# Expert blocks of a two-layer mixture of experts: gate and up as one series of 256 columns, down weights in 16 KB rows, the hidden block turned by VectorE

## The edit

Gate and up are multiplied in one series: each matmul has 256 moving columns, 128 of gate and 128 of up, into one bank, and it starts when both chunks are there. VectorE writes the product in an order by which its own transpose of 32 x 32 blocks gives the input of down, whose rows are loaded as four neighbouring rows (16 KB) a partition instead of four rows of 4 KB that are 128 rows apart. The transpose on TensorE and ScalarE's copy of its result are gone. The dispatch stands ahead of both halves of the combine; the first half stands ahead of down, the second behind it, and the second half uses bank 1 in place of bank 7. ScalarE's copy of the result waits for the second half.

```diff
+        PART_BANKS = [bank[4:], [bank[1]] + bank[4:7]]
@@ TensorE
-                    pe.wait_ge(s["part_added"], n * KD + 4 * half + 8)
+                    pe.wait_ge(s["part_added"], n * KD + 8 + 3 * half)
...
-                        wg, wu, wd = chunk(cs[0], KD, HID), chunk(cs[1], KD, HID), chunk(cs[2], 4, D)
+                        first = cs[0] % RING
+                        gate_up = ring[:, first * SLOT:(first + 2) * SLOT].rearrange("p (w k c) -> p w k c", w=2, k=KD)
+                        wd = chunk(cs[2], 4, D)
...
                             expert_loaded(0)
+                            expert_loaded(1)
...
-                            four_lanes(bank[0], xe, wg, KD, P).then_inc(s["gate_full"], 1)
-                            combine(n, 0)
-                            expert_loaded(1)
-                            four_lanes(bank[1], xe, wu, KD, P).then_inc(s["up_full"], 1)
+                            four_lanes(bank[0], xe, lambda k, m: gate_up[:, :, k, m * P:(m + 1) * P], KD) \
+                                .then_inc(s["gate_up_full"], 1)
...
                             dispatch(bank[3], ...)
+                            combine(n, 0)
+                            expert_loaded(2)
                             pe.wait_ge(s["hid_ready"], n + 1)
-                            pe.transpose(bank[0][:, 0:P], hid, ident).then_inc(s["hidt_full"], 1)
+                            pe.wait_ge(s["y_taken"], n + 1)
+                            four_lanes(bank[2], hid_t.rearrange("p (k s) -> p k s", k=4),
+                                       lambda k, m: wd[:, k, 256 * m:256 * m + 256], 4).then_inc(s["y_full"], 1)
                             combine(n, 1)
-                            expert_loaded(2)
-                            pe.wait_ge(s["hidt_taken"], n + 1)
-                            pe.wait_ge(s["y_taken"], n + 1)
-                            four_lanes(bank[2], hid_t.rearrange("p (k s) -> p k s", k=4), wd, 4, 256).then_inc(s["y_full"], 1)
@@ VectorE
-                    add_parts(n, 0)
                     dv.wait_ge(s["gate_taken"], n + 1)
-                    dv.wait_ge(s["up_full"], n + 1)
-                    tt(hid, silu_g, bank[1][:, 0:P], ALU.mult).then_inc(s["hid_ready"], 1)
+                    by_row = lambda a: a.rearrange("p (q k) -> p q k", k=4)
+                    tt(hid.rearrange("p (k q) -> p q k", k=4), by_row(silu_g), by_row(bank[0][:, P:2 * P]), ALU.mult) \
+                        .then_inc(s["hid_made"], 1)
+                    dv.wait_ge(s["hid_made"], n + 1)
+                    dv.transpose(hid_t, hid).then_inc(s["hid_ready"], 1)
                     place_tokens(n + AHEAD, (n % 8) * width)
+                    add_parts(n, 0)
                     add_parts(n, 1)
@@ ScalarE
-                    ac.wait_ge(s["hidt_full"], n + 1)
-                    act(hid_t, bank[0][:, 0:P], ACT.Copy).then_inc(s["hidt_taken"], 1)
...
                     ac.wait_ge(s["y_full"], n + 1)
+                    ac.wait_ge(s["part_full"], n * KD + KD)
                     act(y_sb, bank[2][:, 0:256], ACT.Copy).then_inc(s["y_taken"], 1)
@@ SyncE
-                      w["expert_w_down"][layer].rearrange("e (k p) n -> e p k n", p=P)]
+                      w["expert_w_down"][layer].rearrange("e (p k) n -> e p k n", p=P)]
-                finished = [sem(f"{k}{layer}") for k in ("gate_full", "up_full", "y_full")]
+                finished = [sem(f"{k}{layer}") for k in ("gate_up_full", "gate_up_full", "y_full")]
```

More of the change, by code:

```diff
@@ L503, in moe @@
                 s = {k: sem(f"{k}{layer}") for k in ("disp_ready", "xq_full", "xq_taken", "xe_taken", "hq_ready",
-                                                      "gate_full", "up_full", "hid_ready", "hidt_full", "hidt_taken", "y_full",
+                                                      "gate_up_full", "hid_ready", "y_full",
                                                       "y_taken", "comb_ready", "part_full", "part_added")}
@@ L529, in combine @@
                         pe.wait_ge(s["y_taken"], n + 1)
-                    pe.wait_ge(s["part_added"], n * KD + 4 * half + 8)
+                    pe.wait_ge(s["part_added"], n * KD + 8 + 3 * half)
                     for j in range(4):
-                        pe.matmul(bank[4 + j][:, 0:ntok], y_sb[32 * j:32 * j + 32, half * P:(half + 1) * P],
+                        pe.matmul(PART_BANKS[half][j][:, 0:ntok], y_sb[32 * j:32 * j + 32, half * P:(half + 1) * P],
                                   comb_t[32 * j:32 * j + 32, 0:ntok], start=True, stop=True, tile_position=(32 * j, 0)) \
@@ L554, in expert_loaded, with four_lanes @@
                                 pe.wait_ge(slot_loaded[cs[i] % RING], pair * 16 + 16 * (cs[i] // RING + 1))
-                            def four_lanes(b, lhs, rhs, nk, width):
+                            def four_lanes(b, lhs, rhs, nk):
                                 for k in range(nk):
                                     for m in range(4):
-                                        last = pe.matmul(b[32 * m:32 * m + 32, 0:width], lhs[:, k, :],
-                                                         rhs[:, k, m * width:(m + 1) * width],
+                                        last = pe.matmul(b[32 * m:32 * m + 32, 0:256], lhs[:, k, :], rhs(k, m),
                                                          start=(k == 0), stop=(k == nk - 1), tile_position=(0, 32 * m))
@@ L1228, in moe @@
                 dv.sem_inc(sem(f"placed{layer}"), 1)
-                s = {k: sem(f"{k}{layer}") for k in ("disp_ready", "gate_taken", "up_full", "hid_ready", "part_full",
+                s = {k: sem(f"{k}{layer}") for k in ("disp_ready", "gate_taken", "hid_made", "hid_ready", "part_full",
                                                       "part_added")}
@@ L1271, in add_parts @@
                         a_ = acc[:, 2 * j + half, 0:ntok]
-                        tt(a_, a_, bank[4 + j][:, 0:ntok], ALU.add).then_inc(s["part_added"], 1)
+                        tt(a_, a_, PART_BANKS[half][j][:, 0:ntok], ALU.add).then_inc(s["part_added"], 1)
                 if prepare:
@@ L1277, in moe @@
                 with dv.Fori(0, total) as n:
+                    dv.wait_ge(s["gate_taken"], n + 1)
+                    by_row = lambda a: a.rearrange("p (q k) -> p q k", k=4)
[3 more added lines that the diff above has]
+                    dv.transpose(hid_t, hid).then_inc(s["hid_ready"], 1)
+                    place_tokens(n + AHEAD, (n % 8) * width)
                     add_parts(n, 0)
-                    dv.wait_ge(s["gate_taken"], n + 1)
-                    dv.wait_ge(s["up_full"], n + 1)
-                    tt(hid, silu_g, bank[1][:, 0:P], ALU.mult).then_inc(s["hid_ready"], 1)
-                    place_tokens(n + AHEAD, (n % 8) * width)
                     add_parts(n, 1)
@@ L1967, in moe @@
                     take_turned(pieces[2][-1])
-                s = {k: sem(f"{k}{layer}") for k in ("xq_full", "xq_taken", "xe_taken", "hq_ready", "gate_full",
-                                                      "gate_taken", "hidt_full", "hidt_taken", "y_full", "y_taken")}
+                s = {k: sem(f"{k}{layer}") for k in ("xq_full", "xq_taken", "xe_taken", "hq_ready", "gate_up_full",
+                                                      "gate_taken", "part_full", "y_full", "y_taken")}
                 def take_quarter(n, b, at):
@@ L1996, in moe @@
                 with ac.Fori(0, total) as n:
-                    ac.wait_ge(s["gate_full"], n + 1)
+                    ac.wait_ge(s["gate_up_full"], n + 1)
                     act(silu_g, bank[0][:, 0:P], ACT.Silu).then_inc(s["gate_taken"], 1)
                     take_quarter(n + 4, bank[3], ((n + 4) % 8) * 256)
-                    ac.wait_ge(s["hidt_full"], n + 1)
-                    act(hid_t, bank[0][:, 0:P], ACT.Copy).then_inc(s["hidt_taken"], 1)
                     take_xe(n + 1, (n + 1) % 8 // 4, (n + 1) % 4)
@@ L2332, in _ @@
             done = po.value_load(cum[0:1, NE - 1:NE], min_val=1, max_val=MOST)
-            po.wait_ge(sem("gate_full1"), done)
-            po.wait_ge(sem("up_full1"), done)
+            po.wait_ge(sem("gate_up_full1"), done)
             po.wait_ge(sem("angle_done"), 3)
```

## The computation

```python
def run(args):                       # one block of tokens of one of the 32 experts
    xb, e = args                     # w_gate, w_up: 1024 x 512, w_down: 512 x 1024
    return (jax.nn.silu(xb @ w_gate[e]) * (xb @ w_up[e])) @ w_down[e]
ys = lax.map(run, (xs, block_e)).reshape(cap, d)
return jnp.zeros((n + 1, d), x.dtype).at[slot_tok].add(ys * slot_w[:, None])[:n]   # combine
```

## Where the time went without the edit

| | before |
|---|---|
| median of 3 runs | 2045.91 us |
| span of the profiled execution | 2049.3 us (its own time is not among the three) |
| PE busy | 1836.0 us, 90% |
| DVE, ACT, POOL busy | 933.9, 570.7, 566.1 us |
| DMA | 574.34 MB in 133956 packets, mean 280 GB/s |
| chain that ended last | PE 68%, DMA 20% (`ring<-in_expert_w_down` alone 16%), DVE 7% |
| L560, the expert matmuls | 13600 instructions, 528.1 us busy |

### Its profile

One profiled execution on the slowest core, in us unless ns is written; L12 is line 12 of the kernel. 1 busy time (PEld: TensorE's weight loads), 2 busy tenths in 40 slices (PEclk: granted clock), 3 DMA queues, 4 the chain that ended last, 5 costly groups with the idle time before them and its releaser, 6 DMA issues.

```text
span 2049.3 us, 55951 instructions
## 1 busy us (share of the span) xinstructions
PE 1836.0 (90%) x22953; PEld 1314.2 (64%) x22954; DVE 933.9 (46%) x2187; ACT 570.7 (28%) x1184; POOL 566.1 (28%) x431
## 2 busy tenths in 40 slices
PE   7999989999999997898989986666668999999998
PEld 4544466666666665654676764554547677788887
DVE  3897165555555555445344432222226995210001
ACT  2002144334343334114443432222223314210000
POOL 0000026666666662001023432222239000100000
PEclk9999989999999999999989999888888999999999
DMA  9844266889999999822069999999997356343320
GB/s 366 329 173 164 69 252 284 340 357 422 420 422 421 420 422 400 322 102 72 7 236 410 402 419 424 420 423 421 422 414 258 123 178 234 124 162 113 136 103 21
DMA packets 133956, 574.34 MB, mean 280 GB/s; under 512 B 4976, under 2 KB 10224, under 8 KB 117360
## 3 DMA queue, kind: packets, MB, share of 16 engines
q1 hardware_dynamic: 133296, 570.72, 70.5%
q10 hardware_dynamic: 576, 2.43, 0.3%
HBM read 572.08 MB, written 1.05 MB: 280 GB/s over the span
## 4 chain that ended last, share of the span: by engine, by line
PE 68%; DMA 20%; DVE 7%; issue 2%; SPq 2%; ACT 2%; DVEq 0%
PE bank L352 24%; PE bank L560 17%; DMA ring<-in_expert_w_down 16%; PE bank L532 6%; PE bank L511 6%; PE bank L984 4%; DVE b L1044 2%; PE bank L611 2%; PE bank L900 1%; ACT b L1860 1%; DMA ring<-in_conv_w_in 1%; PE bank L423 1%; DMA ring<-in_expert_w_up 1%; DMA ring<-in_attn_w_in 1%; DVE b L1666 1%
## 5 line engine op out<-in xcount | busy, mean ns | idle before, releaser
L560 PE MATMUL bank<-ring,b 128*32 128x128 f32 (+1 forms) x13600 | 528.1, 308 | 120.9 <-issue 50.3
L560 PEld LDWEIGHTS bank<-ring,b 128*32 128x32 f32 x13600 | 400.6, 115 | 304.0 <-issue 212.5
L1044 DVE TENSOR_TENSOR h_t<-h_t,bank 128x512 f32<-128x512 f32 (+1 forms) x696 | 350.8, 566 | 494.7 <-PE bank L532 494.6
L1860 ACT ACTIVATE b<-bank 128x128 f32<-128x128 f32 (+4 forms) x549 | 192.7, 377 | 1165.6 <-PE bank L352 393.7
L352 PE MATMUL bank<-h_t,ring 128*128 128x256 f32 (+1 forms) x1600 | 424.4, 428 | 3.8 <-ACT h_t L1860 2.5
L352 PEld LDWEIGHTS bank<-h_t,ring 128*128 128x128 f32 x1600 | 307.9, 193 | 114.3 <-issue 76.0
L2308 POOL TENSOR_SCALAR b<-b 128x1024 f32<-128x1024 f32 (+1 forms) x85 | 195.2, 2297 | 57.0 <-POOL b L2316 33.6
L2316 POOL TENSOR_TENSOR b<-b 128x512 f32<-128x512 f32 (+1 forms) x85 | 89.2, 1049 | 433.4 <-PE bank L532 433.4
L532 PE MATMUL bank<-b 32*128 32x512 f32 (+1 forms) x1392 | 172.0, 565 | 5.4 <-DVE h_t L1044 4.7
L2311 POOL TENSOR_TENSOR b<-b,b 128x1024 f32<-128x1024 f32 (+1 forms) x85 | 161.4, 1899 | 7.1
L1860 ACT ACT_TABLE_LOAD x109 | 139.8, 1283 | 6.7 <-DMA con<-in_consts 4.8
(11 more groups left out here) (299 smaller groups left out, 1526.8 us busy)
## 6 DMA issues: line engine op xcount, KB each, us to landing
ring<-in_expert_w_gate SPq DMA_DIRECT2D x64, 2048.0 KB, 13.2
ring<-in_expert_w_up SPq DMA_DIRECT2D x64, 2048.0 KB, 15.5
ring<-in_expert_w_down SPq DMA_DIRECT2D x64, 2048.0 KB, 15.6
ring<-in_ada_w SPq DMA_DIRECT2D x24, 2048.0 KB, 15.5
ring<-in_w_mod SPq DMA_DIRECT2D x12, 2048.0 KB, 8.6
ring<-in_w_in SPq DMA_DIRECT2D x6, 2048.0 KB, 11.2
ring<-in_w_ffn_gate SPq DMA_DIRECT2D x5, 2048.0 KB, 7.8
ring<-in_w_ffn_up SPq DMA_DIRECT2D x5, 2048.0 KB, 7.8
```

The costliest lines, as they stand in the source:

```text
L560: last = pe.matmul(b[32 * m:32 * m + 32, 0:width], lhs[:, k, :], rhs[:, k, m * width:(m + 1) * width], start=(k == 0), stop=(k == nk - 1), ...
L1044: return dv.tensor_tensor(o, a, b, op)
L1860: return ac.activation(o, i, f, **kw)
```

## Expected

TensorE and transfers were both taken to bound layer 0, transfers layer 1. Layer 0 blocks 10, layer 1 transfers 16 and its PE-bound first 100 us 1, less 1 at the last expert: 26 us, so 2020 us, range 2006 to 2036.

## On the chip

New time over old: 1.0211, so slower.

The changed kernel took 2091.22 us (median of 4 runs, 2086.57 to 2093.49), the kernel before 2047.05 us beside it: a ratio of 1.0211, 95% interval 1.0196 to 1.0226. It is 44 us slower where 27 us less were forecast; the interval leaves open whether that is more than 2%. The profiled execution took 2086.57 us, the lowest of the four, with a span of 2084.6; the profiled execution before had a span of 2049.3.

What follows compares the result with a forecast made beforehand.

Steps and rivals of the forecast that it cites:

- TensorE's transpose (0.20 us): Layer 0 block: dropping this transpose saves 609.87 - 609.67 = 0.20 us; about 48 blocks save 10 us.
- the product and VectorE's transpose hide behind dispatch and the first combine, so the new period is 9.72: Layer 0 block: 1.2 to 1.8 us with hand-overs hide behind about 3 us; period 9.72 us, from 9.92.
- 1 us, at the last expert: Last expert gives 1 us back, as gate waits for up and a half combine stands behind down.
- 0.65 us an expert: Down's load with 16 KB rows: 4.76 us in place of 5.4, so an expert takes 14.3 in place of 14.9.
- 16 us in layer 1: Layer 1 transfers: some 24 of the 30 experts loaded in the loop are transfer-bound, together saving 16 us.
- the number of experts that gain: Layer 1: some 24 of the 30 experts loaded in the loop are transfer-bound.
- one slice of 441 GB/s: A 7.675 us transfer slice holding only gate and up shows 441 GB/s, so one of their chunks takes 4.76 us.
- The forecast's way to slower (2070 us): Layer 0: down waits 0.7 us a block, its rate stays, 48 blocks lose 24 us; slower had chance 0.07.

## Afterwards

### Why the prediction was wrong

The forecast was 2020 us, 27 less than before; the kernel took 2091, 44 more. Three parts of the change each cost 15 to 21 us, and the rest of it gave back 11. They were undone one after the other, each on top of those above it:

| kernel | us | step |
|---|---|---|
| changed | 2091.2 | |
| VectorE's additions ahead of the placing of tokens | 2076.6 | 14.7 |
| also down last in the block, combines around the dispatch | 2055.7 | 20.8 |
| also gate and up in two series, each waiting for its own chunk | 2036.5 | 19.2 |
| the kernel before (as measured beside the last one) | 2047.3 | 10.7 slower than the last: the rows, VectorE's transpose, the new banks, and the first half of the combine behind up |

The steps hold for this order. No other order was run, and the third is larger here than it would be alone: in layer 0 of the changed kernel the blocks were so long that up was mostly there in time (longest waits 1.6 us, and 5.1 at the last expert).

**The main cause** is the longer block of layer 0: 10.74 us on average in place of 9.97, 48 times, 37 of that layer's 42 us. The other 5 lie at its last expert, whose series waited 5.05 us for up. The forecast said 9.72, as TensorE's transpose (0.20 us) was the only thing to change. The matmuls behaved: the transpose went, and the joined series of gate and up even took 3.59 us from start to start in place of some 3.80. What failed was the step "the product and VectorE's transpose hide behind dispatch and the first combine, so the new period is 9.72". They did hide: from the end of the series to the turned hidden block 1.2 us passed (603.14 to 604.31), 1.9 us before down began. Not counted was what stands behind them in VectorE's stream and what TensorE's new order then needs of it.

First, the placing of tokens moved to where GpSimd multiplies. It took 2.02 us in place of 0.28, and the additions stood behind it, for which the second half of the combine waited 0.53 us a block. That this was a collision is shown from both sides: with the additions ahead of the placing the kernel took 2076.6 us, and with GpSimd's multiply cut to 8 of 512 columns and nothing moved it took 2077.7, with the placing at 0.29 us. The Trainium skill, page "SBUF — State Buffer", section "SBUF: two separate sides", says that VectorE and GpSimd share one pair of ports by an exclusive lock, held for a whole instruction by the one that starts first, which VectorE wants in its fast two-port forms or, against a GpSimd operation that reads SBUF, with two inputs from SBUF. This case agrees: the form with one SBUF operand and a per-partition scalar was held for 2.02 us, the one with two SBUF operands for 2.10, and the 32 x 32 transpose was not held.

Second, the order of the block. With a combine as its last part, 1.07 us long and itself waiting for additions, the next gate series began 0.41 to 0.58 us late in nearly every block even when VectorE was in time. With down (1.9 us, and in the traces waiting for nothing) last, the gap fell to 0.26 us at most, none at all in half of the blocks, and the kernel from 2076.6 to 2055.7 us. The reading is that TensorE's sequencer, held by the wait, goes round the loop and loads its bounds with too little work queued. Shown is that most of the gap goes with the order, and that the last 0.1 us a block goes with the joined series; which instructions of the loop fill it was not taken apart. The forecast added up matmuls and did not ask what hid the loop's own time before.

Third, the joined series waits for up and gives both slots back at its end. The forecast gave this 1 us, at the last expert. Undone last, it was worth 19.2 us: 10.9 in layer 0 and 12.9 in layer 1, part of which the stage between took back. Of the 10.9, 9.6 lie at two blocks, which waited 4.3 and 4.2 us for up, then ran the series in 5.1 and 5.4 us in place of 3.66, and so took 15.5 us each. Of the 12.9, some 8 are transfers that started later, as gate's slot comes free a series later: an estimate from the first 131 us of the layer, in which 386 GB/s were moved in place of 412, and 429 in both behind them. In the changed kernel itself layer 1 took 466.0 us, and 455.5 with nothing changed but the rows, so the rest of the change cost it 10.5. In its transfer-bound part the granted clock was 0.82 on average (0.86 before), and after most of the idle times the series took 4.9 to 6.6 us in place of 3.66. How much the clock alone costs was not separated.

**The rows.** The forecast put down at 4.76 us in place of 5.4, 0.65 us an expert, 16 us in layer 1. The direction was right, and the number of experts that gain fits (24 at 0.23 us are 5.5 us); the term that was mis-sized is the gain of one. The rows alone, on the kernel before, gave 7.1 us, 5.8 of them in layer 1: 14.68 us an expert in place of 14.91, so 0.23 us. The mistake was to read one slice of 441 GB/s as the rate of gate and up. Three transfers were under way at once and slices are noisy; with 16 KB rows everywhere the rate is 428 to 429. The Trainium skill, page "DMA: Bandwidth & Descriptors", section "Where 436 GB/s comes from", puts the ceiling at 435 GB/s; by that figure an expert's 6.29 MB need at least 14.46 us, an estimate, and the measured 14.68 lies just above it. The same section puts the limit for transfers out of HBM lower, at about 358 GB/s a core; the 428 measured here, with one core at work, lie above that, and the measurement decides. A term that needs 441 throughout was above the measured rate and the higher of the two ceilings.

The forecast's way to slower (2070 us) had the right sign, was 21 us short, and came by the wrong mechanism: it feared that down would wait for the product and the transpose, and down did not wait for them.

### What to carry to other kernels

When an operation moves, list for every engine what now runs beside it and what stands behind it in its stream; a VectorE operation with 0.27 us between it and GpSimd's multiply has no margin, and one of 0.28 us can become one of 2.0. Let a loop's body end with a long part that waits for nothing. Do not join two series whose inputs arrive one after the other unless both are always early, and ask when each buffer comes free: here the joined form saved 0.2 us of matmuls a block, the block was no shorter for it (9.83 us against 9.78 in two series), and the kernel took 19 us more. Take a transfer's rate from a stretch in which only that kind is under way, not from the best slice of a mixture. With the two series, down last and the additions first, and with the rows and VectorE's transpose kept, the kernel took 2036.5 us, 0.55% less than before (ratio 0.9945, 0.9926 to 0.9964).

### What was new about the hardware

- Four 4 KB rows a partition in place of one of 16 KB cost 0.23 us in a chunk of 2 MB, some 5%: 14.91 against 14.68 us for an expert's three chunks, with gate and up unchanged.
- VectorE's transpose of 128 x 128 float32 in blocks of 32 x 32 took 0.31 us, the same inside GpSimd's multiply and with that multiply cut to 8 columns. The product with a strided output took 0.38 to 0.39 us in place of 0.28.
- VectorE's compare on 128 x 128 float32 took 0.28 us by itself and 2.02 us when it started 0.42 us after GpSimd's multiply of 2.35 us; it ended 0.09 us after the multiply.
- With 256 moving columns in four lanes, 64 matmuls of a series took 3.59 us, 128 of 128 columns some 3.80: the columns set the time nearly alone.
